# Attention keys signalled, and their buffers released, per head instead of per pair of heads

## What was changed

VectorE's signal `a_k` and ScalarE's `a_k_other` are raised once for each head instead of once for each pair. `logits(h)` waits for h + 1 of each instead of h // 2 + 1. The waits before the buffers are written again (`a_logits`) are split in the same way: the first head's buffers need one signal fewer. ScalarE's overwriting of the shared tile `ta[0]` now waits for both signals of the whole pair before. The helper `warm` can take another bank at ("exp", h) with h below 7, but its table has no entry there, so that part issues nothing.

```diff
--- before.py
+++ after.py
@@ -793,7 +793,8 @@
                 elif kind == "ka":
 
                     if n:
-                        act.wait_ge(sem("a_k"), n)
+                        act.wait_ge(sem("a_k"), 2 * n)
+                        act.wait_ge(sem("a_k_other"), 2 * n)
                     act.activation(ta[1][:], ps, ACT.Square).then_inc(sem("a_square"), 1)
                     act.activation(ta[0][:], ps, ACT.Copy).then_inc(done, 1)
                 elif kind == "gate":
@@ -884,13 +885,11 @@
                 elif step[0] == "kother":
 
                     act.wait_ge(sem("a_kn"), step[1] + 1)
-                    if step[1]:
-
-                        act.wait_ge(sem("a_logits"), 2 * step[1])
                     for e in range(2):
+                        if step[1]:
+                            act.wait_ge(sem("a_logits"), 2 * step[1] - 1 + e)
                         p, other = (slice(64 * i, 64 * i + 64) for i in (e, 1 - e))
-                        last = act.activation(k_twice[other, e, :], ta[0][p, :], ACT.Copy)
-                    last.then_inc(sem("a_k_other"), 1)
+                        act.activation(k_twice[other, e, :], ta[0][p, :], ACT.Copy).then_inc(sem("a_k_other"), 1)
                 elif step[0] == "attend":
                     h = step[1]
                     if h >= 0:
@@ -1235,15 +1234,13 @@
                     dve.scalar_tensor_tensor(out=ta[0][:], in0=ta[0][:], scalar=g_ka, in1=ta[1][:], op0=ALU.mult,
                                              op1=ALU.mult).then_inc(sem("a_kn"), 1)
                     dve.wait_ge(sem("a_kn"), j + 1)
-                    if j:
-
-                        dve.wait_ge(sem("a_logits"), 2 * j)
                     for e in range(2):
+                        if j:
+                            dve.wait_ge(sem("a_logits"), 2 * j - 1 + e)
                         p = slice(64 * e, 64 * e + 64)
                         link(dve.tensor_copy(k_twice[p, e, :], ta[0][p, :]))
-                        last = dve.tensor_tensor(k_low[0:64, e, :], ta[0][p, :], k_twice[p, e, :].bitcast(F32),
-                                                 ALU.subtract)
-                    last.then_inc(sem("a_k"), 1)
+                        dve.tensor_tensor(k_low[0:64, e, :], ta[0][p, :], k_twice[p, e, :].bitcast(F32),
+                                          ALU.subtract).then_inc(sem("a_k"), 1)
                 elif step[0] == "attend":
                     h = step[1]
                     if h + 1 < A_HEADS:
@@ -1499,10 +1496,14 @@
             def warm(at):
 
                 n = WARM.get(at, 0)
-                if n:
+                bank = px[0][:, 0:HALF]
+                if at[0] == "exp" and at[1] < A_HEADS - 1:
+                    assert at[1] in (2, 4, 6) or not n
+                    bank = px[1][:, HALF:S]
+                elif n:
                     pe.wait_ge(sem("a_out"), A_HEADS - 1)
                 for _ in range(n):
-                    pe.matmul(px[0][:, 0:HALF], reset[:, 0:P], reset[:, 0:HALF], start=True, stop=True)
+                    pe.matmul(bank, reset[:, 0:P], reset[:, 0:HALF], start=True, stop=True)
 
             def after_aturns():
 
@@ -1511,8 +1512,8 @@
 
             def logits(h):
                 pe.wait_ge(sem("a_q"), 1)
-                pe.wait_ge(sem("a_k"), h // 2 + 1)
-                pe.wait_ge(sem("a_k_other"), h // 2 + 1)
+                pe.wait_ge(sem("a_k"), h + 1)
+                pe.wait_ge(sem("a_k_other"), h + 1)
                 if h >= 2:
                     pe.wait_ge(sem("a_out"), h - 1)
                 if h % 2 == 0:
```

## The program it belongs to

```python
def hybrid_layer(x, mem, ...):
    h = rms_norm(x, norm_in)
    (qa, ka, va, za, qi, ki, wi, qb, fb, ib, gb, qc, zc, gates) = split(h @ w_in)
    qa = rms_norm(qa.reshape(B, S, 8, 64), q_norm_a)
    ka = rms_norm(ka.reshape(B, S, 8, 64), k_norm_a)
    # per query the 256 keys with the best indexer score, ALiBi, softmax
    oa = dsa_attention(qa, ka, va, qi, ki, wi) * silu(za)
    ob = ...                      # recurrence, branch B
    oc = ...                      # memory attention, branch C
    ys = einsum('bsnc,ncd->bsnd', [oa, ob, oc], w_branch)
    return x + (sigmoid(gates) * ys).sum(branches) @ w_out
```

## Where the time went without the edit

| | |
|---|---|
| median of 3 runs | 454.58 us (454.06 to 456.3) |
| profiled execution, its own time | 454.14 us |
| its span, slowest of 8 cores | 452.4 us (443.2 to 452.4) |
| PE busy | 430.9 us, 95% |
| PE weight load busy | 362.5 us, 80% |
| DVE busy | 338.6 us, 75% |
| ACT busy | 224.3 us, 50% |
| POOL busy | 147.8 us, 33% |
| chain that ended last | PE 79%, DMA 8%, ACT 6%, DVE 5% |

### Its profile

One profiled execution on the slowest core, in us unless ns is written; L12 is line 12 of the kernel. 1 busy time (PEld: TensorE's weight loads), 2 busy tenths in 40 slices (PEclk: granted clock), 3 DMA queues, 4 the chain that ended last, 5 costly groups with the idle time before them and its releaser, 6 DMA issues.

```text
span 452.4 us, 6165 instructions; the slowest of 8 cores (443.2 to 452.4 us)
## 1 busy us (share of the span) xinstructions
PE 430.9 (95%) x2412; PEld 362.5 (80%) x2417; DVE 338.6 (75%) x402; ACT 224.3 (50%) x293; POOL 147.8 (33%) x116
## 2 busy tenths in 40 slices
PE   7879999999999999999999999999999998996997
PEld 2647778887888899999999999987867877776765
DVE  3988799572695989998959899797538675685165
ACT  2887763432878666221356213326275625885230
POOL 2362006570011316330584289532022221207100
PEclk9999999989999999999999999999989999996699
DMA  7987791521071160003714550561351180693101
GB/s 218 314 263 241 200 260 45 156 75 48 9 225 46 45 189 2 2 1 97 273 52 138 185 177 12 179 194 48 107 172 48 48 278 0 191 321 139 48 0 46
DMA packets 16782, 57.59 MB, mean 127 GB/s; under 512 B 1905, under 2 KB 1905, under 8 KB 16753
## 3 DMA queue, kind: packets, MB, share of 16 engines
q1 hardware_dynamic: 16754, 57.21, 40.1%
HBM read 56.67 MB, written 0.52 MB: 126 GB/s over the span
## 4 chain that ended last, share of the span: by engine, by line
PE 79%; DMA 8%; ACT 6%; DVE 5%; issue 1%; SPq 1%; ACTq 0%
PE pj L1279 20%; PE pj L1281 20%; PE pj L1280 20%; DMA raw<-in_w 5%; PE px L1670 4%; DMA h_raw<-in_w 3%; PE px L1428 2%; PE pj L1444 2%; PE px L1495 2%; PE px L1437 2%; PE px L1625 1%; PE px L1650 1%; DVE k_low L1244 1%; PE px L1521 1%; PE px L1479 1%
## 5 line engine op out<-in xcount | busy, mean ns | idle before, releaser
L596 POOL TENSOR_TENSOR w_lo<-raw,w_hi 128x1024 fp32r<-128x1024 f32 x41 | 103.1, 2528 | 182.4 <-DVE w_hi L965 116.7
L1279 PE MATMUL pj<-w_hi,h_hi 128*128 128x256 f32 (+1 forms) x358 | 114.7, 320 | 2.2 <-DVE h_lo L948 1.5
L1281 PE MATMUL pj<-w_hi,h_lo 128*128 128x256 f32 (+1 forms) x358 | 112.3, 314 | 0.0
L1280 PE MATMUL pj<-w_lo,h_hi 128*128 128x256 f32 (+1 forms) x358 | 112.2, 313 | 0.0
L971 DVE TENSOR_TENSOR w_lo<-raw,w_hi 128x1024 fp32r<-128x1024 f32 x50 | 70.4, 1429 | 11.0 <-ACT w_hi L704 10.2
L1279 PEld LDWEIGHTS pj<-w_hi,h_hi 128*128 128x128 f32 x358 | 68.2, 191 | 8.2 <-issue 2.9
L704 ACT ACTIVATE w_hi<-raw 128x1024 fp32r<-128x1024 f32 x55 | 56.1, 1054 | 35.4 <-DMA raw<-in_w 32.7
L1281 PEld LDWEIGHTS pj<-w_hi,h_lo 128*128 128x128 f32 x358 | 68.2, 190 | 4.1
L1280 PEld LDWEIGHTS pj<-w_lo,h_hi 128*128 128x128 f32 x358 | 68.3, 191 | 4.0 <-issue 0.2
L1279 PE MATMUL pj<-h_hi,w_hi 128*128 128x512 f32 x144 | 58.2, 404 | 0.0
L1281 PE MATMUL pj<-h_hi,w_lo 128*128 128x512 f32 x144 | 56.8, 394 | 0.0
(11 more groups left out here) (264 smaller groups left out, 715.5 us busy)
## 6 DMA issues: line engine op xcount, KB each, us to landing
raw<-in_w SPq DMA_DIRECT2D x91, 512.0 KB, 5.9
xt<-in_x SPq DMA_DIRECT2D x8, 512.0 KB, 5.4
h_raw<-in_w SPq DMA_DIRECT2D x6, 512.0 KB, 8.5
xt<-in_mem SPq DMA_DIRECT2D x2, 512.0 KB, 9.9
xo<-in_x SPq DMA_DIRECT2D x1, 512.0 KB, 3.4
out<-xo SPq DMA_DIRECT2D x2, 256.0 KB, 2.0
params<-in_params SPq DMA_DIRECT2D x1, 42.5 KB, 11.2
gains<-in_gains SPq DMA_DIRECT2D x1, 8.0 KB
```

The source lines that it names most:

```text
L596: pool.tensor_tensor(lo_of(c), raw_of(c), hi_of(c).bitcast(F32), ALU.subtract).then_inc(sem("w_lo_pool"), 1)
L1279: pe.matmul(o, a_hi, b_hi, start=first, stop=False)
L1280: pe.matmul(o, a_hi, b_lo, start=False, stop=False)
L1281: return pe.matmul(o, a_lo, b_hi, start=False, stop=last)
```

## Expected

The prediction took the kernel to be bound by the loop of attention heads between 325 and 425 us. Waits of 0.4 + 1.5 + 1.1 = 3.0 us, with little for the clock, gave 451.3 us, range 447.5 to 454.8 us.

## Timing with the edit

New time over old: 0.9941, so faster.

| | before | after |
|---|---|---|
| median of 20 runs each | 455.08 us (451.85 to 457.72) | 452.82 us (448.64 to 454.99) |
| ratio after to before, 95% interval | | 0.9941 (0.9914 to 0.9967) |
| profiled execution: slowest span, all cores | 452.4 us (443.2 to 452.4) | 450.6 us (442.0 to 450.6) |
| mean granted clock, all cores | 0.974 to 0.996 | 0.977 to 0.999 |

The change makes the kernel 0.6% faster, about 2.7 us. In some executions the cores of one die show a lower granted clock than the others and the time is some per cent longer; every ratio, and every figure over many executions, leaves them out. The page of after: span, busy time of the engines, and the chain that ended last.

A forecast was written before the change was run, and what follows sets the result against it.

The forecast's parts named there:

- the clock: From 410 to 425 us: shorter idle time may spare some cores part of the half clock, at most some 6 us; little counted.
- the DMA issues: The DMA issues in between were expected to move earlier with TensorE; no size given.
- the releases of buffers: Waits for the release of buffers were met long before and give nothing.
- The third pair of heads: First head's k_low ready at 379.15 us, TensorE idle from 379.68, began at 381.21: 1.5 us to gain.
- The second pair: TensorE had filled up to 345.36 us and waited 0.41 us: at most 0.4 us comes back.
- The fourth pair: Idle time ended with ScalarE's two copies; logits can begin at about 409.0 instead of 410.11 us: 1.1 us.

## Looking back

### Why the time came out as forecast, and what its terms were worth

The kernel was forecast at 451.3 us, 3.3 us below its 454.58 us. It took 452.82, and by the ratio of 0.9941 gained about 2.7 us. That the sum came out near is in part luck: its largest error at one pair (0.24 instead of 1.1 us) is made up for by the clock, which it had at 0.3 us and which is worth some 1.5. The main cause is the one named: TensorE's logits at the start of a pair of heads need the first head's keys alone. With only TensorE's wait for both heads put back, everything else of the change kept, the kernel took 0.9995 (0.9963 to 1.0027) of the time before: without the earlier start of these matmuls there is no gain.

**That the DMA issues move earlier with TensorE: right.** On core 2 those behind the third pair came 1.3 us earlier, counted from the second pair's first logits. No run tests whether that is worth anything.

**That the releases of buffers bring nothing: right, within 0.4%.** That same run kept them, and its interval allows a gain of no more.

**The third pair of heads, forecast at 1.5 us: the wait was right, 1.6 us, but it isn't all that happens there.** The time between the first logits of the second and of the third pair went from 35.3 to 33.7 us in the median of the cores, and back to 35.6 us with the wait restored at this pair alone, which by itself took the kernel to 1.001 (0.997 to 1.0049). Of the 1.6 us, 0.46 is given back at once: the next head's logits follow after 5.42 instead of 4.96 us, as the product between them now waits for ScalarE's copy of the probabilities. On the other side the wait had cost more than its length on some cores. On two of eight in the profile before (waits of 2.38 and 2.04 us) TensorE fell to half clock behind it, and the next head's logits came 8.16 us later instead of 4.96. In four profiles of kernels without this wait no core of 32 fell there.

**The second pair, forecast at up to 0.4 us: that much only on some cores.** TensorE was full until about the time the keys stood. The three cores of eight that had shown a wait of 0.3 to 0.4 us lost it, and with it 0.6 to 0.7 us from the first pair's logits to the second's (19.9 instead of 20.5 to 20.6 us); the others had none.

**The fourth pair, forecast at 1.1 us: the logits' start was right, the gain was not.** ScalarE's two copies into `k_twice` (the first head's, then the second's) are indeed what ended the wait, and the logits now start 1.1 us earlier against them. What the sum left out is that ScalarE must copy the probabilities of head 5 behind both copies, and the next product needs that copy. Three cores at full clock show it, each counted from the start of ScalarE's first key copy. Before, core 1:

```profile
406.46 2.12 ACT L892 ACTIVATE k_twice<-ta 64x1024 fp32r<-64x1024 f32 x2
...
408.80 0.47 PE L1521 MATMUL px<-k_twice,q_both 128*128 128x512 f32 x1 [1.43 <-DVE k_low L1244]
...
409.80 1.89 PE L1670 MATMUL px<-va,pr 128*128 128x65 f32 x16
...
414.13 0.47 PE L1521 MATMUL px<-k_twice,q_both 128*128 128x512 f32 x1 [0.57 <-DVE oa L1257]
```

The kernel with only TensorE's wait put back, core 6:

```profile
401.70 2.14 ACT L892 ACTIVATE k_twice<-ta 64x1024 fp32r<-64x1024 f32 x2
...
404.05 0.47 PE L1522 MATMUL px<-k_twice,q_both 128*128 128x512 f32 x1 [1.25 <-DVE k_low L1242]
...
405.05 1.89 PE L1671 MATMUL px<-va,pr 128*128 128x65 f32 x16
...
409.61 0.47 PE L1522 MATMUL px<-k_twice,q_both 128*128 128x512 f32 x1 [0.80 <-DVE oa L1254]
```

After, core 1:

```profile
402.56 2.14 ACT L892 ACTIVATE k_twice<-ta 64x1024 fp32r<-64x1024 f32 x2
403.83 0.47 PE L1522 MATMUL px<-k_twice,q_both 128*128 128x512 f32 x1 [0.60 <-issue]
...
404.61 1.00 ACT L899 ACTIVATE pr<-px 128x1024 f32<-128x1024 f32 x1
...
405.66 2.00 PE L1671 MATMUL px<-va,pr 128*128 128x65 f32 x16 [0.67 <-ACT pr L899]
...
410.08 0.47 PE L1522 MATMUL px<-k_twice,q_both 128*128 128x512 f32 x1 [1.27 <-DVE oa L1254]
```

The first logits stand at 2.34, 2.35 and 1.27 us: 1.1 us gained. The product with the values stands at 3.34, 3.35 and 3.10 us: 0.24 us left. It stands at 3.09 or 3.10 us on all eight cores after the change. The last head's logits stand at 7.67, 7.91 and 7.52 us: 0.15 to 0.4 us left, the rest turned into TensorE's waits for ScalarE (0.67 us) and for VectorE's output (1.27 us). Other cores at full clock with the old wait had them anywhere from 7.52 to 8.38 us, so what is left there varies from nothing to 0.9 us. At the product, the fourth pair is worth a fifth of what was forecast.

**The clock, to which little was given (0.3 us, for the idle time before the fourth pair alone): this is the term that was too small.** In the profile before, six of eight cores ran at a mean of 0.52 to 0.68 of full clock from 408 to 424 us, behind an idle time of TensorE; matmuls there took 0.63 to 0.77 us instead of 0.39 to 0.47. After the change one core did (0.51), and the others ran at 0.79 to 1.00. That the idle time before the fourth pair costs clock, whatever the keys do, is shown by the kernel before with that idle time filled by twelve matmuls on constant data: 0.9945 and 0.9929 of the time before, in two measurements, as much as the whole change. The Trainium skill, "TensorE: Matmul & The Clock Gate", Part 1, says that a gate passes only part of the clock's pulses, by how busy the array has been recently, with half rate and full rate as its two levels; the trace agrees with 0.50 and 1.00 in stretches of 2 us in which the clock neither falls nor rises.

How the gain divides can be estimated from the spans and mean clocks of all cores in all executions that count (cores with a mean clock under 0.965 left out). Over all kernels, a mean clock lower by 0.01 goes with a span longer by 4.0 us.

| kernel | cores counted | mean span, us | mean clock | span at clock 1.0 by that slope, us |
|---|---|---|---|---|
| before, one chip | 231 | 447.9 | 0.9847 | 441.7 |
| before, another chip | 104 | 447.8 | 0.9839 | 441.3 |
| after | 160 | 445.2 | 0.9885 | 440.6 |
| only TensorE's wait put back | 96 | 448.0 | 0.9856 | 442.2 |
| wait put back at the third pair alone (the other chip) | 55 | 447.5 | 0.9851 | 441.4 |
| wait put back at the fourth pair alone | 72 | 446.1 | 0.9880 | 441.3 |
| before, idle time filled | 96 | 445.3 | 0.9943 | 443.0 |
| after, idle time filled | 40 | 444.8 | 0.9925 | 441.8 |

Of 2.7 us between the first row and that of after, 1.1 us stays at equal clock (0.7 against the other chip) and about 1.5 us (0.0038 of clock times 404) is clock. With the wait put back at the fourth pair alone the mean clock stays within 0.0005 of the change's; with it put back at all pairs, on the same chip, it is lower by another 0.0024. So the clock that the change gains seems to come mostly from the third pair's wait and not from the fourth's, which the change only shortens. That isn't shown: the difference is about twice the scatter of these means. Filling the idle time costs the kernel before 1.3 us at equal clock and returns 3.9 us in clock. This is a fit over cores of more than one chip and not a measurement of its own: the division into about two fifths of waiting and three fifths of clock is an estimate. Shown are that the gain hangs on TensorE's earlier start, and that idle time before these logits costs clock. Still open is how much, if anything, the change gains in a kernel that keeps its clock; the two filled kernels gave 0.9929 and 0.9898 with intervals that overlap.

**The slowest core and the typical one.** The metric takes the slowest of eight. The median core went from 448.1 us to 444.6, the mean core from 447.9 to 445.2, the slowest core's median from 453.9 to 451.1. Fewer cores fall to half clock for long (a mean clock of 0.982 or less: 95 of 232 before, 40 of 96 with only TensorE's wait put back, 33 of 160 after), but with eight cores one nearly always does, in 18 of 20 executions after the change. In the kernel before with the idle time filled it was 2 of 96.

### What to carry to other kernels

A consumer that waits for a pair of results and reads one of them is worth splitting, but price each place separately and follow the released engine to its next wait: where the producer of the second half also stands in front of the consumer's next input, most of the gain turns into that wait. Before pricing a wait of TensorE by its length, look at the granted clock behind it on every core; here a wait of 2.4 us was followed by 3.2 us lost at half clock on one core, and a longer one by nothing on another. And with a metric of the slowest of many cores, an effect that strikes one core in five still strikes nearly every execution (18 of 20).

### What the runs showed of the hardware

- Matmuls that compute nothing can pay. Twelve of them, 2.75 us at full clock, placed in an idle time of 0.8 to 4.2 us made the kernel 0.6 to 0.7% faster (0.9945, 0.9908 to 0.9982; 0.9929, 0.99 to 0.9958), though on the cores with short waits they delayed the logits.
- The same program falls to half clock on some cores and not on others: in the profile before, core 1 waited 1.43 us for the fourth pair's keys and stayed at 1.00 until 425 us, core 2 waited 3.53 us and ran at 0.50 from 410 to 425 us. After the change core 4 waited 2.48 us and fell, while core 3 waited 0.65 us and fell later, at 415 us, behind other short idle times. The length of one wait alone doesn't decide it. At the third pair, of 14 waits of 2.0 us or more in six profiles, ten were followed by half clock (the shortest 2.04 us) and four were not (the longest 3.02 us), though TensorE had been busy all through the nine microseconds before both of these.
- Cores of one die need not share a clock. In a profile of the kernel with only TensorE's wait put back, cores 0 and 1 stood at 0.81 from 400 to 408 us, neither half nor full, while cores 2 and 3 stood at 1.00.
